# The gate columns' bias as a one-row contraction step on TensorE, in place of additions on GpSimd

## The edit

A bias row is loaded to one partition, and `partial_columns` adds it into the first strip by a matmul that contracts over one row of ones. Three of the rows that it takes are loaded as the latent chunk stage starts (TensorE waits for them ahead of its first call there), the fourth as `outputs` starts. The loads of bias rows to all partitions and the two GpSimd additions are left out. GpSimd's products now read the gains and the copied sum. The last early load of an expert slot waits for `gt2` instead of for the additions.

```
-def partial_columns(nc, K, bank, w, used):
+def partial_columns(nc, K, bank, w, used, bias=None):
     for k in range(KT):
...
         if k == 4 and used is not None:
             last.then_inc(used, 1)
+        if k == 0 and bias is not None:
+            nc.tensor.matmul(bank[0:32], K.ones[0:1, 0:32], bias, start=False, stop=False, tile_position=(0, 0), skip_group_check=True)
     return last
...
+        K.gate_bias = A.view(A.low, (2 * D,))
...
             @block.sync
             def _(sp):
+                if lat:
+                    for n, at in enumerate((2, 5)):
+                        sp.dma_start(K.gate_bias[0:1, D * n:D * n + D], K.dram["b_mod"][:, D * at:D * at + D]).then_inc(bias_in, 16)
                 K.W.load_ahead(sp, 2 if lat else 1)
...
-                    partial_columns(nc, K, K.ps[:, (2, 3, 1)[m], :], K.W.take(pe), K.W.used if m else None).then_inc(part_made, 1)
+                    partial_columns(nc, K, K.ps[:, (2, 3, 1)[m], :], K.W.take(pe), K.W.used if m else None,
+                                    K.gate_bias[0:1, 512 * m:512 * m + 512]).then_inc(part_made, 1)
...
                     if lat and (name, i) == ("r1", 0):
+                        pe.wait_ge(bias_in, 32)
                         partial(0)
                         partial(1)
...
-    part, rows, gains, mix = K.part, A.temp(2, D), A.temp(2, D), A.temp(TT, D)
+    part, last_bias, gains, mix = K.part, A.temp(512), A.temp(2, D), A.temp(TT, D)
...
-                for n, at in enumerate((2, 5)):
-                    sp.dma_start(rows[:, n, :], K.dram["b_mod"][0, D * at:D * at + D].partition_broadcast(P)).then_inc(rows_in, 16)
+                sp.dma_start(last_bias[0:1, :], K.dram["b_mod"][:, 5 * D + 512:6 * D]).then_inc(bias_in, 16)
+                for n in range(2):
                     sp.dma_start(gains[:, n, :], K.dram["norm_gains"][2 * n + 1, :].partition_broadcast(P)).then_inc(rows_in, 16)
...
-                sp.wait_ge(biased, 2)
+                sp.wait_ge(gt2_ready, 1)
                 W.load_early(sp, W.first_expert + NB + NX - 1)
...
                 gates(0)
+                pe.wait_ge(bias_in, 16)
                 partial(3)
...
-                pool.wait_ge(rows_in, 64)
-                for n in range(2):
+                pool.wait_ge(rows_in, 32)
+                for n, to, ready in ((0, gt1, gt1_ready), (1, K.gt2, gt2_ready)):
                     pool.wait_ge(gate_read, 2 * n + 2)
+                    if n == 1:
+                        pool.wait_ge(z_ready, 4)
                     both = part[:, 2 * n:2 * n + 2, :].rearrange("p a b -> p (a b)")
-                    nc.gpsimd.tensor_tensor(rows[:, n, :], rows[:, n, :], both, ALU.add).then_inc(biased, 1)
-                    pool.wait_ge(biased, n + 1)
-                    if n == 0:
-                        nc.gpsimd.tensor_tensor(gt1, rows[:, 0, :], gains[:, 0, :], ALU.mult).then_inc(gt1_ready, 1)
-                pool.wait_ge(z_ready, 4)
-                nc.gpsimd.tensor_tensor(K.gt2, rows[:, 1, :], gains[:, 1, :], ALU.mult)
+                    nc.gpsimd.tensor_tensor(to, gains[:, n, :], both, ALU.mult).then_inc(ready, 1)
```

More of the change, by code:

```diff
@@ L1355, in rwkv_chunks_stage @@
     x, xv = (K.a2, K.reset.rearrange("p a t -> p (a t)")) if lat else (A.temp(512), A.temp(512))
+    assert not lat or A.low + 2 * D <= A.high
     halves = ("r0", "r1") if lat else ("r0",)
@@ L1390, in rwkv_chunks_stage @@
         dve_step, pool_step = K.sem(f"c{s}_dve_step"), K.sem(f"c{s}_pool_step")
+        bias_in = K.sem(f"c{s}_bias_landed")
         part_made, part_kept, middle_made = (K.sem(f"c{s}_{n}") for n in ("part_made", "part_kept", "middle_made"))
@@ L1743, in outputs @@
             "rows_landed", "x_landed", "router_landed", "gains_landed"))
-        wr_ready, dve_step, biased = K.sem("o_wr_ready"), K.sem("o_dve_step"), K.sem("o_biased")
+        wr_ready, dve_step, bias_in = K.sem("o_wr_ready"), K.sem("o_dve_step"), K.sem("o_bias_landed")
+        gt2_ready = K.sem("o_gt2_ready")
         with nc.Block() as block:
@@ L1768, in partial @@
                 def partial(m):
-                    partial_columns(nc, K, K.ps[:, part_bank[m], :], W.take(pe), W.used if m else None).then_inc(part_made, 1)
+                    partial_columns(nc, K, K.ps[:, part_bank[m], :], W.take(pe), W.used if m else None,
+                                    last_bias[0:1, :]).then_inc(part_made, 1)
                 def combine(m):
```

## The computation

```
sh1, sc1, gt1, sh2, sc2, gt2 = split(silu(c) @ w_mod + b_mod, 6)
mix = token_mix(h, hc, ...)
x = x + gt1 * rms_norm(mix, g_post_mix)
h2 = rms_norm(x, g_pre_ffn) * (1.0 + sc2) + sh2
x = x + gt2 * rms_norm(ec_moe(h2, w_router, w_gate, w_up, w_down), g_post_ffn)
```

## Baseline

| what | before |
|---|---|
| time, median of 3 runs | 1800.48 us |
| the profiled execution: its time, its span | 1796.39 us, 1794.3 us |
| TensorE busy | 1608.4 us (90%) |
| VectorE busy | 727.2 us (41%) |
| ScalarE busy | 372.0 us (21%) |
| GpSimd busy | 76.5 us (4%), 94 instructions |
| read from HBM | 378.98 MB, 212 GB/s over the span |
| chain that ended last | TensorE 45%, DMA 17%, VectorE 4%, ScalarE 2% |

### One profiled run, no edit

How to read it: one execution, slowest core, us unless ns; L and a number is a source line. 1 busy time by engine, 2 the same in 40 slices (tenths; PEclk the granted TensorE clock), 3 DMA queues, 4 the chain that set the end, 5 groups by cost and what they waited for, 6 DMA issues and landing times.

```text
span 1794.3 us, 28899 instructions
## 1 busy us (share of the span) xinstructions
PE 1608.4 (90%) x12664; PEld 1050.5 (59%) x12664; DVE 727.2 (41%) x1334; ACT 372.0 (21%) x876; POOL 76.5 (4%) x94
## 2 busy tenths in 40 slices
PE   8999999989998866667666999999999999999998
PEld 5675558859744221121111577679974677589963
DVE  2005475576463000000000254646664255646564
ACT  3110134445422010010000235310000225310000
POOL 0000004214120000000000000000000000000000
PEclk9999999989998989898888999999999999999999
DMA  9622211041287999999999832225463622145450
GB/s 378 264 94 95 76 47 50 4 195 44 91 315 314 430 431 431 430 431 430 431 430 431 316 109 80 94 95 224 152 234 142 248 95 94 47 162 187 169 199 24
DMA packets 35582, 381.88 MB, mean 213 GB/s; under 512 B 6977, under 2 KB 10433, under 8 KB 12673
## 3 DMA queue, kind: packets, MB, share of 16 engines
q1 hardware_dynamic: 35458, 380.04, 52.6%
HBM read 378.98 MB, written 1.05 MB: 212 GB/s over the span
## 4 chain that ended last, share of the span: by engine, by line
PE 45%; DMA 17%; DVE 4%; ACT 2%; issue 1%; DVEq 0%; PEldq 0%
PE psum L3082 15%; DMA arena<-in_w_moe 12%; PE psum L3144 7%; PE psum L2463 6%; DMA weight_ring<-in_w_moe 5%; PE psum L2466 4%; PE psum L2126 2%; PE psum L2616 2%; PE psum L2158 1%; PE psum L2604 1%; PE psum L162 1%; PE psum L2095 1%; PE psum L2075 1%; PE psum L2583 1%; PE psum L2492 0%
## 5 line engine op out<-in xcount | busy, mean ns | idle before, releaser
L3082 PE MATMUL psum<-arena 128*128 128x128 f32 x1408 | 165.2, 275 | 1.7 <-DVE arena L3280 1.7
L3082 PEld LDWEIGHTS psum<-arena 128*128 128x128 f32 x1408 | 161.1, 192 | 2.0 <-issue 2.0
L2275 DVE COPY arena<-psum 128x512 f32<-128x512 f32 x16 | 11.1, 692 | 368.2 <-PE psum L2126 368.2
L3082 PE MATMUL psum<-arena,weight_ring 128*128 128x128 f32 x1056 | 126.3, 275 | 6.3 <-DVE arena L3318 4.2
L3082 PEld LDWEIGHTS psum<-arena,weight_ring 128*128 128x128 f32 x1056 | 121.7, 192 | 8.7 <-issue 5.8
L2463 PE MATMUL psum<-arena,weight_ring 128*128 128x256 f32 x512 | 118.5, 382 | 0.3 <-ACT arena L2678 0.3
L1431 PE MATMUL psum<-arena 64*64 64x64 f32 x3328 | 106.8, 220 | 4.3 <-ACT arena L1559 1.5
L1431 PEld LDWEIGHTS psum<-arena 64*64 64x64 f32 x3328 | 99.4, 135 | 11.3 <-issue 3.3
L2463 PEld LDWEIGHTS psum<-arena,weight_ring 128*128 128x128 f32 x512 | 94.5, 189 | 19.1 <-issue 3.0
L3263 DVE TENSOR_TENSOR arena<-weight_ring 128x1024 f32<-128x1024 f32 (+1 forms) x72 | 81.3, 1129 | 51.0 <-PE psum L3144 51.0
L2126 PE MATMUL psum<-arena 128*32 128x512 f32 x480 | 62.9, 651 | 39.2 <-DMA arena<-in_w_moe 39.2
(11 more groups left out here) (511 smaller groups left out, 2327.5 us busy)
## 6 DMA issues: line engine op xcount, KB each, us to landing
weight_ring<-in_w_moe SPq DMA_DIRECT2D x50, 2048.0 KB, 44.5
arena<-in_w_moe SPq DMA_DIRECT2D x46, 2048.0 KB, 44.9
weight_ring<-in_w_in SPq DMA_DIRECT2D x23, 2048.0 KB, 11.7
weight_ring<-in_w_mod SPq DMA_DIRECT2D x12, 2048.0 KB, 9.3
weight_ring<-in_w_gate SPq DMA_DIRECT2D x12, 2048.0 KB, 7.9
weight_ring<-in_w_up SPq DMA_DIRECT2D x12, 2048.0 KB, 7.8
weight_ring<-in_w_down SPq DMA_DIRECT2D x12, 2048.0 KB, 7.8
weight_ring<-in_w_out SPq DMA_DIRECT2D x6, 2048.0 KB, 7.9
```

What stands on the lines that cost most here:

```text
L3082: last = nc.tensor.matmul(K.ps[:, bank, P * n:P * n + P], lhs, rhs, start=(n == 0 and k == 0 and name in ("m1", "m5", "m6")), stop=(k == 3 ...
```

## A guess before measuring

TensorE was taken to bound the kernel where the change acts; 2.4 us for four added matmuls plus 0.6 us of new wait gave +3.0 us, up to 1 us perhaps swallowed: 1802.8 us, range 1799.2 to 1806.0.

## Measured

Change in run time: +0.54%.

The changed kernel took 1809.51 us (median; 1808.43 to 1810.3), beside 1799.35 us for the kernel before measured with it: a ratio of 1.0054, with a 95% interval of 1.0038 to 1.0069. It is slower by 10 us. The forecast was 1802.8 us, with a range to 1806.0 us. All ratios compare fast executions alone; one execution of 3295.74 us, in the series with the row in the third and fourth call, is left out by that.

The account below looks back on a forecast made before the run.

Parts of the forecast that it names:

- the price of the added matmul: Four calls of partial_columns: each added matmul of 512 columns lies on TensorE's path and costs 0.6 us, 2.4 us for four.
- The upper bound: Added matmul in partial_columns: 0.96 us, four times 0.24 us, if it holds its strip and those behind it.
- TensorE bounds these stages: Latent chunks and output stage: TensorE bounds the kernel, so its delay should reach the end nearly in full.
- the wait of 37.88 us: After the first expert frees its slots: the wait for w_moe is the largest; its loads are issued as TensorE frees slots.
- The additions left out on GpSimd: Removed GpSimd work: one addition takes 2.54 us, but it lies off the path.
- the 1 MB of broadcast rows: Broadcast rows, 1 MB less to load: they were not waited for, so off the path.
- VectorE's slower products: Output stage, first gate's pair, line 1975: 3.43 us against 0.88 us elsewhere, but TensorE didn't wait for VectorE there.
- The wait of the last early load for `gt2`: Output stage: the load is issued at 520.87, behind the second fold, so its new wait is hidden.
- The wait for the bias rows ahead of the first call: Start of the latent chunks: loads are issued only as the stage starts, so 0.6 us is allowed; no row shows it.
- up to 1 us was allowed: Behind the added work: later waits may swallow up to 1 us of the +3.0 us.

Follow-up runs that it names:

- run 370: No label of a run: in "matmuls that run 370 us later", run is a verb and 370 us a time.

## Looking back

### Why the prediction was wrong

**The main cause of the measured outcome** is the shape of the added matmul. In the third call of the kernel after, the matmul over 128 rows ahead of the one row had 0.97 us to itself, from 488.66 us, the one row 0.97 us, from 489.63 us, and only at 490.60 us did the other seven begin, which took 1.92 us: 3.86 us for the call, and about as much for the fourth. With a step of the neighbours' own shape in the same place the third call took 2.76 us, and the time was 1.0011 of that of the kernel before (0.9996 to 1.0026). With the four one-row matmuls left out, the changed kernel took 0.9987 of the time of the kernel before (0.9971 to 1.0004); with one-row matmuls of zeros added to the kernel before, and nothing else, it took 1.0056 (1.0038 to 1.0075), as the change did (1.0054).

**The step that failed: the price of the added matmul.** The prediction took 0.6 us for each of the four, between 0.24 us (the strips overlap it) and 0.96 us (it holds its own strip and those behind it). In the two calls at full clock it cost 1.94 us: 0.97 us for the row alone, and 0.97 us for the first strip, which now has the array for itself too. The upper bound was made for a matmul like its neighbours, and for such a one it holds: with a step over 128 rows in the same place a call took 2.76 us, 0.84 us more than before. What the sum left out was that the one row runs beside none of the strips. Where it stands in the call sets how much that costs: behind the eight matmuls, where the shape changes once inside the call, the call took 0.98 us more, and between them, where it changes twice, 1.94 us. The traces show these times. No run has one-row matmuls in two strips side by side, so it isn't shown whether the change of shape or the single row keeps it from sharing.

**The sum with the right term.** Two calls at the start of the latent chunks stretched from 4.85 to 7.61 us, two others by 1.94 us each: 6.6 us. With that in place of 2.4 us the forecast of 1802.8 us would have been 1807.0 us, above its range to 1806.0 us. Between the start of the latent chunks and the first long wait for expert weights the changed kernel took 228.30 us and 228.54 us in its two profiled executions, the kernel before 221.93 us and 222.40 us: 5.9 to 6.6 us more, so that the stretched calls came through almost whole.

**What was right.** TensorE bounds these stages, and its delay is carried to the end: from the first long wait for expert weights to the end the two profiled executions of the changed kernel took 1177.5 us and 1178.0 us, the first of the kernel before 1177.8 us. Its second took 1180.4 us, at a granted clock of 0.83 from 980 to 990 us, where the first had 1.00. That the wait of 37.88 us is the largest, as the prediction has it, holds only up to there; the same chain has longer ones behind it, as this one of 44.49 us, but the argument doesn't need it to be the largest:

```profile
678.15 44.49 DMA weight_ring<-in_w_moe
```

The additions left out on GpSimd and the 1 MB of broadcast rows were off the path, and so were VectorE's slower products beside GpSimd (3.43 us a pair before, 2.61 us after, 0.88 us elsewhere in this stage): without the one-row matmuls the kernel with all of this took the same time as before. The wait of the last early load for `gt2` stayed hidden: the product ends at 532.04 and the load, which also waits for other work of that stage, is issued at 533.92.

**Two smaller terms.** The wait for the bias rows ahead of the first call, for which 0.6 us were allowed, cost nothing: that call began 2.01 us after the first matmul of its stage, before and after. And of the delay 0.2 us were swallowed, by the wait ahead of the output stage (1.25 us before, 1.04 us after), where up to 1 us was allowed.

**What stays open.** The stretched calls are 6.6 us, the medians differ by 10 us. The other 3 to 4 us come with the one-row matmuls as well, since a row of zeros in each call of the kernel before brings 9 us; but the intervals of the three series begin at 6.8 to 7.2 us, so that little of it is certain. Of the three traces of kernels with the row between the strips in all four calls two are of the shortest execution of their series (1804.32 of 1804.32 to 1817.24 us, and 1804.67 of 1804.67 to 1812.48 us), and they show the stretched calls and hardly more. The third, of 1809.04 us, began the latent chunks 6.6 us later than the first execution of the kernel before, ahead of any changed instruction, 4.84 us of them after a wait for a weight load at 29 us, with a granted clock of 0.75 from 20 to 40 us; another execution of the changed kernel had 0.91 there and began the next stage at 43.02 us, as the kernel before. Such a loss at 29 us can't be an effect of matmuls that run 370 us later. In the router's stretch, behind the output projection, two kernels with one-row matmuls ahead of it (the row behind the strips, and the row in the third and fourth call) lost 2.7 us, at a clock of 0.50 to 0.60. Executions of one kernel lost clock at different places: the first of the changed kernel from 32.25 to 39.53 us, at 0.50, behind a wait of 2.16 us, the second from 24.76 to 28.20 us, at 0.56, behind one of 0.38 us, with 1.00 from 29 to 40 us. What takes the clock down isn't shown. Whether such stretches are more frequent with the one-row matmuls isn't shown: the mean granted clock was 0.9620 over ten executions with rows of zeros in all four calls and 0.9626 over 31 of the kernel before, and single executions range from 0.957 to 0.968. Rows in the first two calls alone cost 5.4 to 10 us, with 2.8 us on view, rows in the other two 4 to 9.2 us, with 6.4 us on view.

### What to carry to other kernels

The work of the added matmul (one row, 32 columns) said little here about its price among the strips that share the array, so look at the shape of what stands before and behind such a matmul. A one-row step between 128 x 32 strips cost 1.94 us, behind them 0.98 us, and a step of the neighbours' own shape 0.84 us, against additions on another engine that nothing waited for, and whose removal gave nothing that could be told from zero (0.9987, 0.9971 to 1.0004). Before work is moved to the engine that sets the path, its price there has to be read from a row of the same shape in the same company; where there is none, one run with a row of zeros gives it.

### What the runs showed of the hardware that was not expected

A one-row matmul of 512 f32 columns (1 x 32 weights) takes 0.97 us of TensorE at full clock, about the time of one of 128 rows that runs alone (0.98 us), so its missing 127 rows saved nothing here. And single executions of one kernel differ by more than many changes do: the kernel before ranged from 1796.64 to 1808.69 us on one chip. How much of this is the clock isn't shown, but two traces show a part: a stretch at half clock near 30 us (0.50 from 32.25 to 39.53 us), behind a wait of 2.16 us, made one execution of the changed kernel 4.84 us late before any changed instruction ran, and in the kernel before the part behind the first long wait took 1180.4 us with a clock of 0.83 from 980 to 990 us, 1177.8 us with 1.00.
